# Context weights issued from a second DMA queue, and the order of work changed in the context windows, the attention loops, the merge and the last down product

**Profile.** How to read it: one execution, slowest core, us unless ns; L and a number is a source line. 1 busy time by engine, 2 the same in 40 slices (tenths; PEclk the granted TensorE clock), 3 DMA queues, 4 the chain that set the end, 5 groups by cost and what they waited for, 6 DMA issues and landing times.

```text
span 623.6 us, 8423 instructions; the slowest of 8 cores (618.6 to 623.6 us)
## 1 busy us (share of the span) xinstructions
PE 596.6 (96%) x3167; PEld 505.6 (81%) x3167; DVE 456.1 (73%) x531; ACT 414.4 (66%) x589; POOL 67.4 (11%) x168
## 2 busy tenths in 40 slices
PE   7989999999999999989899999989999899999996
PEld 7989987888888888779689888878868777788885
DVE  3775788553346499997766664899798858899994
ACT  5775566787757357969576554758547546977882
POOL 3111351232212001000031001000000000000000
PEclk9989999999999999999899999989999999999999
DMA  7843683311110019895132220668989857999960
GB/s 246 290 137 109 203 204 142 101 35 67 35 35 34 35 48 290 259 320 198 68 105 99 102 102 1 203 203 270 332 240 346 294 194 244 330 345 320 342 249 34
DMA packets 31848, 112.42 MB, mean 180 GB/s; under 512 B 3776, under 2 KB 4288, under 8 KB 31808
## 3 DMA queue, kind: packets, MB, share of 16 engines
q1 hardware_dynamic: 31808, 111.89, 54.9%
HBM read 111.35 MB, written 0.52 MB: 179 GB/s over the span
## 4 chain that ended last, share of the span: by engine, by line
PE 76%; DVE 13%; DMA 5%; ACT 4%; issue 2%; SPq 0%; DVEq 0%; ACTq 0%
PE ps L656 23%; PE ps L681 7%; PE ps L835 6%; PE ps L836 6%; PE ps L837 6%; DVE wL L1629 5%; PE ps L998 4%; DMA wraw<-in_wstream 3%; PE ps L859 2%; PE ps L701 2%; PE ps L703 2%; PE ps L702 2%; PE ps L1168 2%; PE ps L1169 2%; PE ps L1170 2%
## 5 line engine op out<-in xcount | busy, mean ns | idle before, releaser
L1629 DVE TENSOR_TENSOR wL<-wraw,wH 128x1024 fp32r<-128x1024 f32 x145 | 175.8, 1244 | 12.4 <-ACT wH L1197 10.3
L1197 ACT ACTIVATE wH<-wraw 128x1024 fp32r<-128x1024 f32 x151 | 155.5, 1054 | 26.4 <-PE ps L656 11.4
L1795 DVE SCALAR_TENSOR_TENSOR acc<-ps,pcol,acc 128x1023 f32<-128x1023 f32 (+5 forms) x36 | 41.3, 1148 | 59.4 <-ACT acc L1299 58.6
L835 PE MATMUL ps<-uH,wH 128*128 128x512 f32 x160 | 64.2, 401 | 0.6 <-DVE sc L1744 0.6
L837 PE MATMUL ps<-uH,wL 128*128 128x512 f32 x160 | 63.2, 395 | 0.0
L836 PE MATMUL ps<-uL,wH 128*128 128x512 f32 x160 | 63.2, 395 | 0.0
L656 PE MATMUL ps<-wH,a0H 128*128 128x512 f32 x128 | 52.7, 412 | 5.4 <-DVE wL L1629 3.9
L656 PE MATMUL ps<-wH,a1H 128*128 128x512 f32 (+1 forms) x144 | 56.3, 391 | 1.0 <-issue 0.7
L1629 DVE TENSOR_TENSOR wL<-wffn,wH 128x1024 fp32r<-128x1024 f32 x45 | 52.8, 1221 | 5.6 <-ACT wH L1197 4.0
L656 PE MATMUL ps<-wL,a1H 128*128 128x512 f32 (+1 forms) x144 | 55.4, 385 | 0.0
L656 PE MATMUL ps<-wH,a1L 128*128 128x512 f32 (+1 forms) x144 | 55.2, 383 | 0.0
(11 more groups left out here) (323 smaller groups left out, 1264.3 us busy)
## 6 DMA issues: line engine op xcount, KB each, us to landing
wraw<-in_wstream SPq DMA_DIRECT2D x151, 512.0 KB, 6.0
wffn<-in_wstream SPq DMA_DIRECT2D x45, 512.0 KB, 12.9
xin<-in_x_win SPq DMA_DIRECT2D x4, 512.0 KB, 9.2
wraw<-in_wstream SPq DMA_DIRECT2D x4, 344.0 KB, 9.5
kvt<-in_x_win SPq DMA_DIRECT2D x2, 512.0 KB, 8.9
sc<-in_x_win SPq DMA_DIRECT2D x2, 512.0 KB, 8.2
mtok<-in_mem SPq DMA_DIRECT2D x2, 512.0 KB, 10.3
sc<-in_bar SPq DMA_DIRECT2D x1, 512.0 KB, 5.4
```

Of the source, the lines that this page charges most:

```text
L835: mm(dst, w, uH[:, b0:b1, k, :], start=(k == 0), stop=False)
L1197: act.activation(hi, src, ACT.Copy).then_inc(w_hi, 1)
L1629: dve.tensor_tensor(lo, src, hi.bitcast(F32), ALU.subtract).then_inc(w_lo_d, 1)
L1795: dve.scalar_tensor_tensor(out=acc[:, t % 2, a + back:S], in0=conv_out(t)[:, 0:S - a - back], scalar=col(CW + tap * XC + j), in1=acc[:, t ...
```

**Starting point.**

- median of 3 runs: 627.02 us (624.08 to 627.41)
- the profiled execution: 625.5 us
- its span on the slowest core (core 0): 623.6 us
- spans of the eight cores: 618.6 to 623.6 us
- PE busy on core 0: 596.6 us, 96%
- DVE / ACT / POOL busy: 456.1 / 414.4 / 67.4 us
- DMA: 112.4 MB, 180 GB/s mean

**Reference program.**

```
u  = rms(x) * norm_mix
A  = sparse attention: 16 heads of 64, one key/value head from a low-rank latent (c_kv, 256 columns);
     an indexer (8 heads) picks the 256 best keys of each row; softmax over them
B  = sliding attention over 128 rows: 16 heads, 2 key/value heads, a sink per head
C  = Mamba-2 scan: causal convolution, chunk states, decay, gate silu(z), grouped rms
x  = x + (sum over A, B, C of sigmoid(gate) * (branch @ w_branch)) @ w_out
x  = x + cross attention of rms(x) to 256 memory rows (4 heads of 256)
x  = x + (silu(rms(x) @ W_g) * (rms(x) @ W_u)) @ W_down          # hidden width 2816
```

**Modification.**

- **Opening, queues**: the four "ctx" chunks are issued by ACT, as its very first instructions ahead of its table load; SP issues x 0, the parameter rows, x 1, x 2, x 3, then the stream.
- **Opening, order**: windows 0 and 1 are cut in two: k-steps 0 and 1, then the next block's turn, then the other six. From window 2 on PE does one turn ahead of each window (turn 7 ahead of window 6). ACT rounds blocks 0 and 1 ahead of the next sum of squares, DVE makes their rests ahead of scaling the next block.
- **Sliding loop**: the gate's product stands ahead of the wait for `m_g`; the first scores of the sparse part (`a_scores(0)`) are made in two halves in the last two steps, ahead of values 6 and 7; ACT copies pair 0 ahead of exp 1.
- **Sparse loop**: ACT copies ahead of exp at step 1 and from step 12; DVE's `a_values(0)` goes ahead of its copy of step 9; `decays(0)` goes ahead of the values of step 16.
- **Merge**: DVE makes the rest of dsa1's third chunk ahead of y (L2004) and that of its fourth ahead of the first merge; ACT rounds two chunks of mem0 ahead of the second table load.
- **Cross attention**: ACT copies xq1 out one chunk earlier.
- **End**: `turn_hidden(5)` goes ahead of the last chunk of `down(4)`; the last down product is made half by half, each half counted on its own, and DVE's two additions wait each for its half.

```
@@ sync: the opening
             window(0)
             sp.dma_start(prow[:, :], ap["prow"]).then_inc(s_par, 16)
-            chunk(0)
-            window(1)
-            for c in range(1, n_ctx):
-                chunk(c)
-            window(2)
+            for i in range(1, 3):
+                window(i)
             window(3)
             chunk(n_ctx)
@@ tensor: the opening (window(i, ks) does the k-steps ks; its waits with k 0, its count with k 7)
             keep_warm(12)
-            turn_block(1)
-            window(0)
-            for i in range(1, NB):
-                if i < 5:
+            for i in range(2):
+                window(i, range(CTX_K))
+                turn_block(i + 1)
+                window(i, range(CTX_K, KT))
+            for i in range(2, NB):
+                if i < NB - 1:
                     turn_block(i + 1)
-                if i == 4:
-                    turn_block(6)
-                if i == 5:
-                    turn_block(7)
                 window(i)
@@ tensor: the sliding loop
                 if u < PAIRS:
                     b_scores(u)
+                if u < len(in_sliding):
+                    gemm(in_sliding[u][0], only=in_sliding[u][1])
+                if u == PAIRS:
+                    pe.wait_ge(b_mx0, HEADS)
+                if u >= PAIRS:
+                    a_scores(0, (u - PAIRS,))
                 if u == 2:
                     pe.wait_ge(m_g, MT)
-                if u < len(in_sliding):
-                    gemm(in_sliding[u][0], only=in_sliding[u][1])
@@ tensor: the sparse loop
-            pe.wait_ge(b_mx0, HEADS)
             for u in range(HEADS + 2):
...
-                if u < HEADS:
+                if 1 <= u < HEADS:
                     a_scores(u)
+                if u == HEADS:
+                    pe.wait_ge(a_mx0, HEADS)
+                    decays(0)
...
                 if u == HEADS:
-                    pe.wait_ge(a_mx0, HEADS)
-                    for n in range(3):
+                    for n in range(1, 3):
                         decays(n)
@@ tensor: down(c), and the last one written out
                 for i in range(count):
+                    if c == FFC - 2 and i == count - 1:
+                        turn_hidden(FFC - 1)
...
-            turn_hidden(FFC - 1)
-            down(FFC - 1)
+            pe.wait_ge(f_lo, FFC)
+            for half in range(2):
+                for i in range(count):
...
+                last.then_inc(w_used, 1)
@@ scalar
+            for c in range(n_ctx):
+                _, _, kn, _, n = chunks[c]
+                act.dma_start(raw_of(c)[0], ap["wstream"][c, :, 0:kn * n]).then_inc(raw_of(c)[1], 16)
             nc.scalar.preload_act_table_set("natural_log_exp_and_others")
             for i in range(NB):
+                if i in (1, 2):
+                    rounded(i - 1)
...
-                if i >= 1:
+                if i >= 3:
                     rounded(i - 1)
...
             for u in range(PAIRS + 1):
+                if u == 1:
+                    b_copy(0)
                 if u < PAIRS:
                     b_exp(u)
-                if u >= 1:
+                if u >= 2:
                     b_copy(u - 1)
...
+                copy_first = u == 1 or u >= len(in_sparse)
+                if copy_first:
+                    a_copy(u - 1)
                 if u < HEADS:
                     a_exp(u)
-                if u >= 1:
+                if u >= 1 and not copy_first:
                     a_copy(u - 1)
...
+            round_past("dsa0")
+            round_past("dsa1", 2)
             nc.scalar.preload_act_table_set("natural_log_exp_and_others")
-            round_past("dsa0")
             round_past("dsa1")
...
-                round_past(f"xq{i}")
+                round_past(f"xq{i}", i)
                 done(act, f"xq{i}")
@@ vector
                 gained(i)
+                if i < 2:
+                    rest(i)
                 if i < NB - 1:
                     scaled(i + 1)
-                rest(i)
+                if i >= 2:
+                    rest(i)
...
+                if u == HEADS // 2 + 1:
+                    a_values(0)
                 if u >= 1:
                     a_copy(u - 1)
-                if u == HEADS // 2 + 1:
-                    a_values(0)
...
+            rest_past("dsa0", 1)
             dve.wait_ge(d_off, GROUPS)
...
-            rest_past("dsa0", 1)
+            rest_past("dsa0")
             merge(0, "dsa", 0, 0)
...
-                done(dve, f"dn{FFC - 1}")
+                dve.wait_ge(w_used, n_chunks - n_ctx - 1 + half)
                 dve.tensor_tensor(xres[:, a], ps[:, 6 + half, :], xres[:, a], ALU.add).then_inc(o_add, 1)
```

More of the change, by code:

```diff
@@ L689, in turn_block, with window @@
                 turn_row(banks(2 + 2 * (i % 2)), x_raw[i % N_XIN]).then_inc(x_tr, 1)
-            def window(i):
+            def window(i, ks=range(KT)):
                 b = block_no(i)
-                pe.wait_ge(u_lo, i + 1)
-                if i >= 3:
-                    pe.wait_ge(sm_out, i - 2)
+                if 0 in ks:
+                    pe.wait_ge(u_lo, i + 1)
+                    if i >= 3:
+                        pe.wait_ge(sm_out, i - 2)
                 dst = ps[:, (6, 7, 1)[i % 3], 0:CTX]
-                for k in range(KT):
+                for k in ks:
                     if i == 0 and k % CTX_K == 0:
@@ L703, in window @@
                     last = mm(dst, uL[:, b, k, :], cH[:, k, :], start=False, stop=(k == KT - 1))
-                last.then_inc(sm, 1)
+                if KT - 1 in ks:
+                    last.then_inc(sm, 1)
             def keep_warm(n):
@@ L926, in b_scores, with a_scores @@
                 last.then_inc(b_s, 1)
+            def a_scores(u, halves=(0, 1)):
+                if u >= 2:
+                    pe.wait_ge(a_mx0, u - 1)
+                for half in halves:
+                    a = slice(half * 512, (half + 1) * 512)
+                    dst = ps[:, 4 + 2 * (u % 2) + half, :]
+                    mm(dst, dqs[:, u // 2, u % 2, :], kh[:, a], start=True, stop=False)
+                    last = mm(dst, dqs[:, u // 2, u % 2, :], kl[:, a], start=False, stop=True)
+                if 1 in halves:
+                    last.then_inc(a_s, 1)
             def b_turn(u):
@@ L968, in from_set @@
                             ready={0: (st_lo, 2 * (s - 1) + 1), 4: (st_lo, 2 * (s - 1) + 2)})
[L971 to L979, removed]
             def a_turn(u):
@@ L1179, in _ @@
                 down(c - 1)
-            turn_hidden(FFC - 1)
-            down(FFC - 1)
+            c0, count, _, _ = tiles[f"dn{FFC - 1}"]
+            assert count == 2
+            pe.wait_ge(f_lo, FFC)
+            for half in range(2):
+                a = slice(half * 512, (half + 1) * 512)
+                dst = ps[:, 6 + half, :]
+                for i in range(count):
+                    k = 4 * (FFC - 1) + i
+                    lo_ready(pe, c0 + i)
+                    w, wl = wH[:, slot(c0 + i), a], wL[:, slot(c0 + i), a]
+                    mm(dst, hT_H[:, k, :], w, start=False, stop=False)
+                    mm(dst, hT_H[:, k, :], wl, start=False, stop=False)
+                    last = mm(dst, hT_L[:, k, :], w, start=False, stop=(k == FT - 1))
+                last.then_inc(w_used, 1)
         @block.scalar
@@ L1568, in _ @@
                 act.sem_inc(free_of(f"xq{i}"), 1)
+            round_past("xq1")
             act.wait_ge(c_q, 4)
```

**Outcome.** Change in run time: -1.7%.

The changed kernel takes 615.9 us, median of six runs (615.0 to 616.6), against 627.2 for the kernel before; the ratio is 0.9828, with a 95% interval of 0.9803 to 0.9852. Forecast were 613.5 and a range of 610.5 to 619. The number is inside, but its largest term, the opening, gave nothing; the clock, the term of rival 3, gave part of it back.

A forecast was written before the change was run, and what follows sets the result against it. PE, busy 596.6 of 623.6 us, bounds the kernel; its idle time, lower clock and tail can be won. 625.5 less 11.85 (3.95 + 1.5 + 1.2 + 0.5 + 0.6 + 0.9 + 0 + 1.4 + 1.8) gives 613.65, predicted 613.5, range 610.5 to 619.

The forecast's parts named there:

- its largest term, the opening: Windows of the opening end at 50.85 against 54.8: 3.95 us gained, bounds 3.3 and 4.95.
- rival 3: The clock stays up in the stretches from 300 and 400 too: up to 2.1 more gained, 611.5; chance 0.13.
- T: Opening: time x 0 has landed and ACT squares it, 4.15 before, forecast 5.15, with 1.0 for ctx 0 beside it.
- the 14 at which the text called itself wrong: Opening: the forecast is wrong if window 0 starts after 14; 12.0 to 13.0 was expected on core 0.
- the first rival: The opening gives nothing: ctx on a second queue delays x 0 or x 1 by 4 us or more; 617.6, chance 0.17.
- T + 45.7: Opening: forecast end of the last window, counted from x 0's landing, all at the upper clock level.
- The sliding loop's 1.5: Sliding loop: gate's product and earlier copy of pair 0 fill PE's waits, 1.5 of 1.9 us gained.
- The sparse loop's 3.2: Sparse loop: 1.2 at step 1, 0.5 from step 12, 0.6 at step 9, 0.9 at step 16.
- Rival 2: DVE and ACT take back the middle: of its 6.1 gain 1.5 stay; 618.25, chance 0.13.
- Merge at 0: Merge: removing PE's 2.1 wait gains 0, as DVE is full there; bounds 0.3 slower to 2.1 faster.
- Cross attention, 1.4: Cross attention: earlier copy of xq1 removes PE's 1.4 wait for the bank; bounds 1.0 and 1.4 gained.
- End: End: 1.1 from `turn_hidden(5)` one chunk earlier, 0.7 from DVE's first addition under the second half's matmuls; 1.8 in all.

The follow-up runs named there:

- one_queue: Experiment 1: the changed kernel with all four context chunks issued from SyncE's queue again, every reordering kept; spans 609.0, last window's copy at 51.55.
- 10: The kernel of `one_queue` timed again in two further sets; spans 609.5 and 609.8, ratio to the kernel before 0.9768.
- 3: The kernel before with only the second queue added; last window's copy 56.49 instead of 54.17, spans 622.7 against 621.0.
- one_queue_third: The kernel of `one_queue` run in the third set; last window's copy at 52.13, spans 609.8, 612.4 to 613.5 us in four runs.
- 2: The changed kernel with the whole opening (queue and orders) of the kernel before; last window's copy at 54.56, spans 612.2.
- 8: `one_queue` with the sliding loop and the place of `a_scores(0)` of the kernel before; spans 611.6, 2.1 more.
- 9: `one_queue` with the merge and the weights around it in the order of the kernel before; spans 610.2, 0.7 more.
- behind_square: Against `one_queue`: ScalarE issues context chunks 1 to 3 behind its square of block 0, SyncE the rest; windows end at 59.01, spans 616.5.

**Why the prediction was right in its number and wrong in a step.**

- **The opening, T.** The step that failed is "I take 1.0, as no other transfer is under way then". On core 0 everything up to x 3 and chunk 3 was issued by 3.9. T became 6.2 to 8.5 (median 7.1) instead of 5.15, and window 0 began on core 0 at 15.2, past the 14 at which the text called itself wrong. It was not the amount that was wrong: before x 0's last packet, 338 to 475 KB of ScalarE's queue had moved, and the forecast had put chunk 0's 344 in front. It was the rate. By 4.5 us x 0 had 124 to 128 of its 128 packets through before, and 65 to 116 after, and then comes a poor stretch that both kernels have: from 5.0 to 5.5, 8 to 86 KB moved before and 12 to 129 after, against 96 to 204 between 3.0 and 3.5. So 344 KB cost 2.6 us and not the 1.0 of full rate. What makes that stretch poor is open. Undoing the queue gives 2.4 to 3.0 back (experiments 1 and 10), adding it alone costs 2.3 (3). The Trainium skill (DMA: Bandwidth & Descriptors, section on issuing engines not being separate DMA queues) says that transfers of two engines interleave and only issue time is saved; the trace agrees, with x 0 at 7.1 instead of 4.56. It stood behind the first rival, whose result for the opening, nothing, is what came, though from a smaller delay (2.6 instead of 4 or more), as the orders gave less too.
- **The opening, from T on.** T + 45.7 was 1.8 short of the changed kernel's 47.5, and 0.9 of the best with one queue (46.6). The first 0.9 is the slow turn of block 0, where the sum is at the upper level throughout: on core 0 that turn took 0.7 longer than in `one_queue_third`, and every window from window 1 on, counted from T, comes 0.7 later (the last copy at T + 47.3 against 46.6). The other 0.9 is in the last two windows: up to the start of window 6 core 0 of `one_queue_third` keeps to the forecast (T + 37.8 where the sum has 38.1), but the two then take 8.4 instead of 2 x 3.78, with a wait of 0.3 on VectorE's rest of block 7, and the copy starts 0.4 behind them. At unchanged T the orders were worth 3.0 (54.56 against 51.55, experiments 1 and 2), where the forecast had 4.95. The double turn's wait is gone, with the fall of the clock behind it, as forecast.
- **The middle.** The sliding loop's 1.5 measured 1.3. The sparse loop's 3.2 (1.2 + 0.5 + 0.6 + 0.9) measured 3.5 (1.2 - 0.3 + 2.1 + 0.5). Rival 2, that DVE and ACT take it back, is refuted by the table: 0.3 came back, between exp 8 and the last.
- **Merge at 0.** 0.13, for its reason: the wait was split into 0.8 at the fourth chunk and 1.0 at mem0, "some 2 still".
- **Cross attention, 1.4.** The wait on L1568 is gone, but the weight stream's landings, which ScalarE waits for there, scatter by more than the term: core 1 won 1.9, the medians 0.5. Before, PE had that wait on three cores of eight (1.4 on core 0, 1.3 and 0.8), and the term was read from one.
- **End.** 1.8 forecast, 1.82 measured. After the last matmul one addition follows, 0.69 on core 0 at 609.03.
- **The clock.** The forecast left the falls near 300 and 400 in, "since waits of over 1 us remain near both places". The longest that remained are 0.9 and 1.0, and it fell at neither. Experiments 8 and 9 bring the old waits back, and falls with them. On core 0 this was worth 1.6 + 0.6 = 2.2, rival 3's 2.1.

So on core 0 (623.6 to 612.2, 11.4 less) the opening gave 0.7 instead of 3.95, the clock 2.2 instead of nothing, and the rest 8.5 instead of 7.9, of which 2.0 is the scattering stage at xq1. An opening 3.3 too good and a clock 2.2 too bad partly cancel; that the number came out within 2.4 is in part luck, and 612.4 to 613.5 is what the kernel without the second queue takes. The slowest core is now core 7, at 613.7: x 0 was squared there at 8.40 (on the three latest cores 8.4 to 8.5), and the chain carries that to the end.

**What to carry to other kernels.**

Before a transfer is moved to another engine's queue, list what is in flight beside it and when each is first wanted. Where the engines are full, one queue in the order of need gives each transfer the whole rate in its turn; a second queue takes its share from whatever is in flight, so what is wanted later has to be held back (6.4 us here for one wait), and even so it did not beat one queue in any run here. A first load that PE waits for can cost the clock behind it as well. A wait of PE under which another engine is full is worth little in itself (0.13 for 2.1), but look whether the clock falls behind it.

**What the runs showed of the hardware that was not expected.**

- Two queues that both have packets waiting move them about one for one. On core 7 after, in the microsecond from 3.0, 42 packets of 4096 bytes of SyncE's queue ended and 36 of 2752 bytes of ScalarE's; in `one_queue`, same core and microsecond, 68 of the former and 6 of the latter, with the parameter row's 118 small ones. In `behind_square`, core 3, microsecond from 12.0, it was 38 and 41.
- DMA issues on ScalarE start under a table load that stands ahead of them (at 0.83, under a load from 0.80 to 2.08), while a table load behind issues waits for them (3.43). Four issues took 2.61.
- The granted clock shows the lower level in some stretch between 8 and 17 us on five cores after, beside the wait of up to 2.7 for the parameter row, and 1.00 on the three others. But these were as slow: their matmuls of `keep_warm` came every 0.21 us until 14.0 to 14.2, and every 0.11 after. From first square to last window the five took 47.3 to 47.8, the three 47.5 to 47.6. In this opening the spacing of equal matmuls tells more than the granted clock does.
- Whether the clock falls behind the same waits differs from core to core (two of eight, six of eight). The runs don't settle what makes the difference.
